# Splitting the squares of the forgetting heads' norms and moving the work around them

## The chip, the cores and the metric

One NeuronCore of a Trainium2 chip runs the whole program. TensorE (PE in the profile; PEld is its weight load) multiplies, ScalarE (ACT) evaluates functions, VectorE (DVE) and GpSimd (POOL) do elementwise work, SyncE (SP) starts most transfers. Each engine takes its instructions in order from its own queue and waits on semaphores. The metric is the device time of one execution in microseconds (us); less is better.

## What is computed

One layer on 512 tokens of width 1024 in float32: three attention branches (retention, forgetting attention, memory attention), each projected, gated and added, then an output projection and a mixture of experts. The change lies in the forgetting branch ("fox"), 16 heads of 64:

```python
log_f = jax.nn.log_sigmoid((ff + b_forget[l]).astype(jnp.float32))
fo = forgetting_attention(rms_norm(heads(fq, FOX_HEADS), fox_q_norm[l]),
                          rms_norm(heads(fk, FOX_HEADS), fox_k_norm[l]),
                          heads(fv, FOX_HEADS), log_f)
y_fox = fo.reshape(b, s, FOX_WIDTH) @ w_o_fox[l]
...
def rms_norm(x, gain):
    y = xf * lax.rsqrt(jnp.mean(xf * xf, axis=-1, keepdims=True) + EPS)
...
    cum = jnp.cumsum(log_f, axis=1).transpose(0, 2, 1)
    def block(args):        # 128 queries against all keys
        logits = (jnp.einsum('bhqd,bhkd->bhqk', qi, kh).astype(jnp.float32) * scale
                  + ci[..., None] - cum[:, :, None, :])
        logits = jnp.where(key_pos[None, :] <= q_pos[:, None], logits, -jnp.inf)
        p = jax.nn.softmax(logits, axis=-1).astype(v.dtype)
        return jnp.einsum('bhqk,bhkd->bhqd', p, vh)
```

## The kernel before

**Chunks, quarters, slots.** The mixing half is a stream of weight chunks of 128 x 1024 (`CHUNKS`): eight for v (`fv`), then `fq` and `fk` of each pair of heads, with `ff` (the forget gate's logits) after the first pair, then eight for the fox gate (`g_fox`), eight for the output projection (`o_fox`), and so on. Each chunk is used in four quarters of six fp32r matmuls (L579), and each quarter is a slot. A weight chunk is split ahead of use into a rounded high part (ScalarE, `split_hi`, L861 `w_split`) and the remainder (VectorE, `split_lo`, L1223), two chunks ahead (`AHEAD`); the split of a chunk stands at the first quarter, directly after `after_chunk` of the chunk just finished.

**The table of steps.** `schedule()` assigns every other step to a slot, and every engine walks the slots in that order; no engine reorders. For each pair of heads: two norms (one for q, one for k); four score steps for query blocks of 128, with 128, 256, 384 and 512 keys, two slots apart; a scaling of the probabilities one slot after each score; a transposition ("turn") of them two slots after it; and, nine slots after the first score, the weighted sum of v (`fox_pv`). The last pair's score steps are three slots apart.

**One score step.** TensorE: q times k for both heads (L673, fp32, 64 rows each), then a bias matmul per head that adds the running sum of log gates (L676, `pick_r`, 128 rows, fp32r). VectorE: adds the mask and takes the minimum (L1390). ScalarE: the exponential with its sum (L861, `work<-work,stat`). VectorE: reciprocal of the sum (L1402) and scaling (L1403). TensorE: turns (L587). ScalarE: evicts the turned tiles (`big<-ps`). TensorE: `fox_pv` (L693).

**One norm.** When the chunk of q or k is done, ScalarE squares the tile from PSUM, then VectorE copies it with its gain (L1294, waiting for the square). TensorE averages the squares in fp32 (L653, one 128x128 matrix, which the profile shows as two instructions). ScalarE makes the seed of the reciprocal root (three activations), GpSimd refines it and multiplies (L1657 to L1677, five operations). There is one buffer for the seed, so a seed waits until the norm ahead of it is refined. The copies, q and k have two buffers each.

**The log gates.** After chunk `ff` ScalarE takes the logarithm; VectorE sums it along the tokens and splits the sum (L1301 to L1308).

**The gates.** Sigmoid needs another function table than exponential and logarithm. So the first `LATE_GATES` = 3 tiles of the fox gate are copied raw, and when the next gate tile comes, ScalarE loads the table and makes the three sigmoids and its own.

## Time and profile before

| | |
|---|---|
| median of 3 runs | 1251.67 us (1248.17 to 1252.32) |
| profiled execution | 1251.33 us, its span 1249.5 us |
| TensorE busy, share of the span | 1194.9 us, 96% |
| VectorE | 739.3 us, 59% |
| ScalarE | 670.3 us, 54% |
| GpSimd | 322.6 us, 26% |
| granted TensorE clock, mean | 0.986 of full |

The chain that ended last is 87% TensorE. The fox heads' stage runs from 56 us (chunk `fq` 0) to 279 us (the last weighted sum); the fox gate's chunks lie in its last part. Matmul records are pipelined, so their own lengths overlap: the distance between two starts is what a piece takes.

### The profile page before, as it was taken

The numbers are of one execution on the slowest core, as the hardware profiler recorded it, in microseconds if no ns is written. First come the engines' busy times: TensorE is split into PE (matmuls) and PEld (weight loads), VectorE is DVE, ScalarE is ACT, GpSimd is POOL, SyncE is SP. The second block draws the span as 40 slices with busy tenths as digits, with TensorE's granted clock in tenths as the row PEclk, the third lists the DMA queues.
The fourth block names the chain that finished last, engine by engine and source line by source line (L and its number), as shares of the span: only waits on it lengthen the run. The fifth ranks groups of instructions, "written<-read, shape, count | busy, mean of one in ns | idle before, by whom it ended". The sixth has DMA issues, their size and how long they took to land.

```text
span 1249.5 us, 16581 instructions
## 1 busy us (share of the span) xinstructions
PE 1194.9 (96%) x5559; PEld 950.0 (76%) x5559; DVE 739.3 (59%) x1045; ACT 670.3 (54%) x1030; POOL 322.6 (26%) x278
## 2 busy tenths in 40 slices
PE   7999999989999999999999999999968999999995
PEld 5876666668888777778888777778857888888884
DVE  4756556532323465543555554345366999999994
ACT  5456666642122244344535445633254888888884
POOL 3066546300002254342104353000000222232221
PEclk9999999999999999999999999999969999999998
DMA  6221111113223222223224521124375999999992
GB/s 237 97 71 51 52 51 51 35 51 102 92 94 109 89 89 76 77 84 118 89 97 136 168 84 51 51 80 163 106 269 195 361 388 390 386 382 384 384 386 28
DMA packets 57081, 193.84 MB, mean 155 GB/s; under 512 B 9338, under 2 KB 10106, under 8 KB 56896
## 3 DMA queue, kind: packets, MB, share of 16 engines
q1 hardware_dynamic: 51648, 183.14, 40.3%
q0 software_dynamic: 5088, 9.74, 3.4%
q8 instruction: 35, 0.57, 0.2%
q10 hardware_dynamic: 288, 0.21, 0.1%
q14 instruction: 22, 0.18, 0.0%
HBM read 189.09 MB, written 12.58 MB: 161 GB/s over the span
## 4 chain that ended last, share of the span: by engine, by line
PE 87%; ACT 3%; DVE 3%; POOL 2%; issue 2%; DMA 2%; POOLq 0%; ACTq 0%; SPq 0%; DVEq 0%
PE ps L579 40%; PE ps L794 20%; PE ps L572 11%; PE ps L673 2%; ACT work L861 2%; PE ps L587 2%; PE ps L693 2%; PE ps L720 1%; PE ps L707 1%; PE ps L676 1%; PE ps L782 1%; PE ps L745 1%; PE ps L653 1%; PE ps L557 1%; PE ps L733 1%
## 5 line engine op out<-in xcount | busy, mean ns | idle before, releaser
L579 PE MATMUL ps<-h_split,w_split 128*128 128x512 f32 x1752 | 443.8, 404 | 0.0
L579 PEld LDWEIGHTS ps<-h_split,w_split 128*128 128x128 f32 x1752 | 325.0, 188 | 88.7 <-issue 23.4
L1223 DVE TENSOR_TENSOR w_split<-big,w_split 128x1024 fp32r<-128x1024 f32 x137 | 190.3, 1390 | 166.9 <-ACT w_split L861 165.9
L794 PE MATMUL ps<-h_split,o_split 128*128 128x512 f32 x1152 | 272.5, 394 | 6.2 <-DVE h_split L1487 4.8
L794 PEld LDWEIGHTS ps<-h_split,o_split 128*128 128x128 f32 x1152 | 214.7, 189 | 50.6 <-DVE h_split L1487 5.3
L861 ACT ACTIVATE h_split<-big 128x1024 fp32r<-128x1024 f32 (+1 forms) x200 | 206.5, 1044 | 67.8 <-PE ps L794 34.9
L1487 DVE TENSOR_TENSOR h_split<-big,h_split 128x1024 fp32r<-128x1024 f32 x192 | 229.1, 1221 | 18.5 <-ACT h_split L861 14.0
L861 ACT ACTIVATE w_split<-big 128x1024 fp32r<-128x1024 f32 x137 | 144.2, 1054 | 111.7 <-PE ps L579 57.2
L579 PE MATMUL ps<-o_split,w_split 128*128 128x512 f32 (+1 forms) x768 | 156.7, 363 | 1.1 <-DVE work L1294 0.9
L579 PEld LDWEIGHTS ps<-o_split,w_split 128*128 128x128 f32 x768 | 131.0, 188 | 23.8 <-issue 1.9
L861 ACT ACTIVATE work<-ps 128x512 f32<-128x512 f32 (+1 forms) x96 | 51.3, 540 | 122.8 <-PE ps L579 41.4
L1657 POOL TENSOR_TENSOR work<-work 128x512 f32<-128x512 f32 (+1 forms) x29 | 35.0, 1208 | 275.4 <-ACT work L861 275.4
L572 PE MATMUL ps<-w_split,h_split 128*128 128x512 f32 x336 | 77.7, 390 | 0.0
L572 PE MATMUL ps<-w_split,o_split 128*128 128x512 f32 x288 | 68.6, 399 | 9.2 <-DVE w_split L1223 9.0
L572 PEld LDWEIGHTS ps<-w_split,h_split 128*128 128x128 f32 x336 | 62.8, 188 | 12.9
L861 ACT ACTIVATE big<-ps 128x512 f32<-128x512 f32 (+3 forms) x102 | 46.1, 485 | 48.3 <-PE ps L579 31.5
L572 PEld LDWEIGHTS ps<-w_split,o_split 128*128 128x128 f32 x288 | 55.1, 193 | 21.1 <-DVE w_split L1223 9.6
L861 ACT ACTIVATE work<-work,stat 128x128 f32<-128x128 f32 (+3 forms) x64 | 35.6, 557 | 49.6 <-DVE stat L1390 38.8
L861 ACT ACTIVATE o_split<-ps 128x512 fp32r<-128x512 f32 x66 | 37.3, 592 | 43.0 <-PE ps L693 21.5
L1726 POOL COPY row_i<-rows_i 128x1 int32 (+1 forms) x16 | 5.7, 358 | 186.8 <-DVE rows_i L1580 164.1
L1745 POOL DMA_INDIRECT out_x<-work,out_i x15 | 24.0, 1598 | 94.6 <-ACT work L861 94.6
L1390 DVE CUSTOM_DVE_ANT_0 work<-ps,work 128x128 f32<-128x128 f32 (+3 forms) x64 | 28.7, 485 | 30.2 <-PE ps L676 30.2
(212 smaller groups left out, 1209.8 us busy)
## 6 DMA issues: line engine op xcount, KB each, us to landing
big<-in_experts SPq DMA_DIRECT2D x192, 512.0 KB, 6.6
big<-in_w SPq DMA_DIRECT2D x137, 512.0 KB, 3.3
big<-in_xT SPq DMA_DIRECT2D x4, 512.0 KB, 7.0
big<-in_x SPq DMA_DIRECT2D x1, 2048.0 KB, 7.9
out_x<-big SPq DMA_DIRECT2D x4, 512.0 KB, 4.0
h<-big SPq DMA_DIRECT2D x4, 512.0 KB, 7.3
work<-in_decay POOLq DMA_DIRECT2D x4, 256.0 KB, 3.0
big<-in_memT SPq DMA_DIRECT2D x1, 1024.0 KB, 5.6
```

The lines of the kernel that those rows point to most:

```text
L572: last = mm(ps[:, bank, :], x[:, a, 2 * kp + kk, tt * P:(tt + 1) * P], w[:, kk * 512:(kk + 1) * 512], start=(kp == 0 and kk == 0 and n == ...
L579: last = mm(out, w[:, k * P:(k + 1) * P], x[:, a, k, :], start=(k == 0 and n == 0), stop=(k == KT - 1 and n == 2))
L587: last = nc.tensor.transpose(ps[:, TURN + n % 2, k * P:(k + 1) * P], (prob if n < soft["mem", 0] else mem_p)[:, n % 2, k * P:(k + 1) * P], ...
L673: mm(ps[:, SCORE + e, 0:P * (r + 1)], fox_q[rows, pair % 2, r * P:(r + 1) * P], fox_k[rows, pair % 2, 0:P * (r + 1)], start=True, stop=False)
L693: last = mm(ps[FOX_DIM * e:FOX_DIM * (e + 1), PV, k * P:], fv[:, k, head * FOX_DIM:(head + 1) * FOX_DIM], fox_pt[:, e, k, k * P:], start=( ...
L794: last = mm(ps[:, first_bank + half, :], x[:, a, kk, :], w[:, half * 512:(half + 1) * 512], start=(kk == 0 and n == 0), stop=(kk == depth ...
L861: return nc.scalar.activation(out, in_, func, **kw)
L1223: nc.vector.tensor_tensor(w_split[:, 1, c % SPLIT, :], raw[:, c % RAW, :], f(w_split[:, 0, c % SPLIT, :]), ALU.subtract).then_inc(lo_ready, 1)
L1390: nc.vector.tensor_tensor_reduce(logits[:, j % 2, 0:w], ps[:, SCORE + j % 2, 0:w], mask_w[:, S - w:S], 1.0, 3.0e38, ALU.add, ALU.min, stat ...
L1487: V.tensor_tensor(ew_split[:, 1, k % E_SPLIT, :], e_raw[slot], f(ew_split[:, 0, k % E_SPLIT, :]), ALU.subtract).then_inc(e_lo, 1)
L1657: link(tt_(t, v, r, ALU.mult))
L1745: nc.gpsimd.indirect_dma_start(dram["out"], row(out_i[:, 0:1], 0), y_rows, None, bounds_check=S - 1, oob_is_err=False, compute_op=ALU.add) ...
```

## The change

- The squares of q and k are split on VectorE in a step of its own, `fox_sq`: a cast to fp32r and a subtraction, into `sq_r`. TensorE then averages both parts with two fp32r matmuls. `norm` stands two slots behind `fox_sq`.
- VectorE's copy of q and k waits for the chunk, and ScalarE's square waits for the copy; it was the other way round. TensorE waits for both before it writes the tile's bank again.
- The copies, `fox_q` and `fox_k` get three buffers (the third copy uses `rot2`).
- All score steps of a pair come eight slots later.
- From the second chunk of the fox heads to the last gate chunk both halves of a weight split stand at the second quarter of a chunk, not at the first.
- The bias matmuls of a score step use 64 rows each; `pick_r` and the split running sum are laid out twice for that.
- `LATE_GATES` is 6.

```diff
-LATE_GATES = 3
+LATE_GATES = 6
...
-        put(base + 8 * p + 5 + late, "norm", 2 * p)
-        put(base + 8 * p + 9 + late, "norm", 2 * p + 1)
+        for half in range(2):
+            put(base + 8 * p + 5 + 4 * half + late, "fox_sq", 2 * p + half)
+            put(base + 8 * p + 7 + 4 * half + late, "norm", 2 * p + half)
         step = 3 if p == PAIRS - 1 else 2
-        first = base + 8 * p + 18
+        first = base + 8 * p + 26
...
+        def split_quarter(c):
+
+            return 1 if FIRST["fq"] < c < FIRST["o_fox"] else 0
...
+                    if CHUNKS[tiles[t - 2]][0] in ("fq", "fk"):
+                        pe.wait_ge(sq_ready, squares_by(*norm_of_chunk(*CHUNKS[tiles[t - 2]])))
...
-                            pe.wait_ge(sq_ready, squares_by(j, 0))
+                            pe.wait_ge(fox_sq, j + 1)
...
-                            if j in FOX_NORMS:
-                                last = mm(ps[:, STAT, :], avg[:, 0, :], sq[:, j % 2, :], start=True, stop=True)
-                                continue
                             for a in range(2):
-                                last = mm(ps[:, STAT, 0:width], avg_r[:, 1, :], sq_r[:, a, e, 0:width],
+                                last = mm(ps[:, STAT, 0:width], avg_r[:, 0 if j in FOX_NORMS else 1, :],
+                                          sq_r[:, a, 1 if j in FOX_NORMS else e, 0:width],
...
-                            mm(ps[:, SCORE + e, 0:P * (r + 1)], pick_r[:, head + e:head + e + 1].to_broadcast([P, P]),
-                               cum_r[:, 0:P * (r + 1)], start=False, stop=True).then_inc(sc_done, 1)
+                            rows = slice(FOX_DIM * e, FOX_DIM * (e + 1))
+                            mm(ps[:, SCORE + e, 0:P * (r + 1)], pick_r[rows, head + e:head + e + 1].to_broadcast([FOX_DIM, P]),
+                               cum_r[rows, 0:P * (r + 1)], start=False, stop=True).then_inc(sc_done, 1)
...
                 if slot % 4 == 0:
                     if c:
                         after_chunk(c - 1)
-                    if c > 1 and c + AHEAD < len(CHUNKS):
-                        split_hi(c + AHEAD)
+                if slot % 4 == split_quarter(c) and c > 1 and c + AHEAD < len(CHUNKS):
+                    split_hi(c + AHEAD)
...
-                    dve.wait_ge(sq_ready, squares_by(n, e))
-                    if n >= 2 and n in FOX_NORMS:
-                        dve.wait_ge(normed, normed_by["norm", n - 2])
+                    if n in FOX_NORMS:
+                        dve.wait_ge(w_used, c + 1)
+                    else:
+                        dve.wait_ge(sq_ready, squares_by(n, e))
+                    if n >= 3 and n in FOX_NORMS:
+                        dve.wait_ge(normed, normed_by["norm", n - 3])
...
-                    if c + AHEAD < len(CHUNKS):
-                        split_lo(c + AHEAD)
+                if slot % 4 == split_quarter(c) and c + AHEAD < len(CHUNKS):
+                    split_lo(c + AHEAD)
...
+                    elif what == "fox_sq":
+                        dve.wait_ge(sq_ready, squares_by(j, 0))
+                        if j:
+                            dve.wait_ge(stat_ready, sum_no["norm", j - 1] + 1)
+                        link(nc.vector.tensor_copy(sq_r[:, 0, 1, :], sq[:, j % 2, :]))
+                        nc.vector.tensor_tensor(sq_r[:, 1, 1, :], sq[:, j % 2, :], f(sq_r[:, 0, 1, :]),
+                                                ALU.subtract).then_inc(fox_sq, 1)
```

The change moves instructions in three places. First VectorE at the 256-wide score step of a pair; names after "waits" are semaphores, `hi_ready` counts ScalarE's halves of the weight splits, `prob_ready` its exponentials. Before:

```order
L1294 TENSOR_SCALAR work<-ps,gains 128x512 [waits normed,sq_ready]
L1223 TENSOR_TENSOR w_split<-big,w_split 128x1024 [waits hi_ready]
L1390 ISA work,stat<-ps,work 128x256 [waits prob_ready,sc_done]
L1390 ISA stat 128x1
...
L1402 RECIPROCAL stat<-stat 128x1 [waits prob_ready]
L1403 TENSOR_SCALAR work<-work,stat 128x256 [waits dve_chain]
```

and in the change:

```order
L1312 TENSOR_SCALAR work<-ps,gains 128x512 [waits normed,w_used]
L1419 ISA work,stat<-ps,work 128x256 [waits prob_ready,sc_done]
L1419 ISA stat 128x1
...
L1238 TENSOR_TENSOR w_split<-big,w_split 128x1024 [waits hi_ready]
L1431 RECIPROCAL stat<-stat 128x1 [waits prob_ready]
L1432 TENSOR_SCALAR work<-work,stat 128x256 [waits dve_chain]
...
L1404 CAST sq_r<-work 128x512 [waits stat_ready,sq_ready]
L1405 TENSOR_TENSOR sq_r<-work,sq_r 128x512 [waits dve_chain]
```

The weight split has moved from ahead of the reductions to between them and the scaling, and the split of the squares follows the scaling; the 512-wide step has the same order.

Second ScalarE at the same step: the square (`work<-ps`), the split, the exponentials (`work,stat`), the evictions (`big<-ps`). Before:

```order
L861 ACTIVATE work<-ps 128x512 [waits stat_ready,w_used]
L861 ACTIVATE w_split<-big 128x1024 [waits w_used,landed1]
L861 ACTIVATE work,stat<-work,stat 128x256 [waits turned,sc_read] x2
L861 ACTIVATE big<-ps 128x128 [waits pv_done,turned] x2
L861 ACTIVATE work<-ps,cst 128x512 [waits stat_ready,normed]
```

and in the change:

```order
L872 ACTIVATE work<-ps 128x512 [waits fox_sq,tile_dve]
L872 ACTIVATE work,stat<-work,stat 128x256 [waits turned,sc_read] x2
L872 ACTIVATE big<-ps 128x128 [waits pv_done,turned] x2
L872 ACTIVATE w_split<-big 128x1024 [waits w_used,landed1]
L872 ACTIVATE work,stat<-work,stat 128x384 [waits turned,sc_read] x2
```

The split has moved behind two exponentials and two evictions.

Third VectorE at the log gates, early in the stage. Before:

```order
L1301 MEMSET work 16x512 [waits gate_log]
...
L1308 TENSOR_TENSOR sq_r<-work,sq_r 16x512 [waits dve_chain]
L1223 TENSOR_TENSOR w_split<-big,w_split 128x1024 [waits hi_ready]
L1294 TENSOR_SCALAR work<-ps,gains 128x512 [waits normed,sq_ready]
L1223 TENSOR_TENSOR w_split<-big,w_split 128x1024 [waits hi_ready]
L1390 ISA work,stat<-ps,work 128x128 [waits sc_done]
```

and in the change:

```order
L1319 MEMSET work 16x512 [waits gate_log]
...
L1330 TENSOR_TENSOR sq_r<-work,sq_r 16x512
L1238 TENSOR_TENSOR w_split<-big,w_split 128x1024 [waits hi_ready]
L1312 TENSOR_SCALAR rot2<-ps,gains 128x512 [waits w_used]
L1238 TENSOR_TENSOR w_split<-big,w_split 128x1024 [waits hi_ready]
L1404 CAST sq_r<-work 128x512 [waits stat_ready,sq_ready]
L1405 TENSOR_TENSOR sq_r<-work,sq_r 128x512 [waits dve_chain]
```

Behind the log gates the copy no longer waits for the square but the square for it, and the split of the third norm's squares (which TensorE's third average waits for) is queued behind two weight splits.

## Rows read from the trace of the kernel before

**Rows 1.** Stage table: us, busy time (instructions) per engine, clock, DMA; six pairs.

```profile
105.67:243.43 137.76, 135.94 (x685) 90.77 (x685) 83.30 (x225) 87.41 (x210) 74.25 (x60) 1.00 0.14 47
```

**Rows 2.** Waits, 70 to 260 us: who <- for whom: total us, times, longest.

```profile
PE ps L693 <- ACT big L861: 2.1, 7, 0.3
```

**Rows 3.** Timeline, TensorE: start us, us, engine line op, tiles, count [idle before].

```profile
113.56 0.50 PE L676 MATMUL ps<-sq_r,pick_r 128*128 128x256 f32 x2
...
115.49 1.02 PE L653 MATMUL ps<-work,avg 128*128 128x512 f32 x2
...
117.83 0.92 PE L673 MATMUL ps<-work 64*128 64x384 f32 x4
118.67 0.61 PE L676 MATMUL ps<-sq_r,pick_r 128*128 128x384 f32 x2
119.12 0.60 PE L587 MATMUL ps<-ident,work 128*128 128x128 f32 x4
...
123.48 0.73 PE L676 MATMUL ps<-sq_r,pick_r 128*128 128x512 f32 x2
...
129.15 1.06 PE L587 MATMUL ps<-ident,work 128*128 128x128 f32 x8
...
279.11 16.66 PE L579 MATMUL ps<-h_split,w_split 128*128 128x512 f32 x72
```

**Rows 4.** Timeline, VectorE: the first reductions of three score steps.

```profile
114.66 0.42 DVE L1390 CUSTOM_DVE_ANT_0 work<-ps,work 128x256 f32<-128x256 f32 x1
...
119.15 0.56 DVE L1390 CUSTOM_DVE_ANT_0 work<-ps,work 128x384 f32<-128x384 f32 x1 [2.35 <-PE ps L676]
...
124.44 0.68 DVE L1390 CUSTOM_DVE_ANT_0 work<-ps,work 128x512 f32<-128x512 f32 x1
```

**Rows 5.** Timeline, ScalarE: first exponential of two steps, and what follows their evictions.

```profile
115.12 0.51 ACT L861 ACTIVATE work<-work,stat 128x256 f32<-128x256 f32 x1 [1.64 <-DVE stat L1390]
...
116.61 0.69 ACT L861 ACTIVATE work<-ps,cst 128x512 f32<-128x512 f32 x1
...
125.16 0.72 ACT L861 ACTIVATE work<-work,stat 128x512 f32<-128x512 f32 x1 [2.13 <-DVE stat L1390]
...
127.33 0.68 ACT L861 ACTIVATE work<-ps,cst 128x512 f32<-128x512 f32 x1
```

**Rows 6.** Timelines of ScalarE, VectorE and TensorE at the last pair's last turn.

```profile
269.96 1.04 ACT L861 ACTIVATE w_split<-big 128x1024 fp32r<-128x1024 f32 x1
...
271.03 1.23 DVE L1223 TENSOR_TENSOR w_split<-big,w_split 128x1024 fp32r<-128x1024 f32 x1 [6.14 <-ACT w_split L861]
...
273.00 1.94 PE L587 MATMUL ps<-ident,work 128*128 128x128 f32 x8 [4.43 <-DVE work L1403]
```

**Rows 7.** Stage table as in rows 1, the time just behind that wait.

```profile
273.00:274.60 1.60, 1.60 (x9) 1.60 (x9) 0.45 (x1) 0.48 (x1) 0.00 (x0) 0.50 0.82 287
```

**Rows 8.** Timelines around the log gates: ScalarE's two seeds, VectorE, TensorE's third norm.

```profile
65.71 0.69 ACT L861 ACTIVATE work<-ps,cst 128x512 f32<-128x512 f32 x1 [2.09 <-PE ps L653]
...
74.80 0.69 ACT L861 ACTIVATE work<-ps,cst 128x512 f32<-128x512 f32 x1 [4.84 <-POOL work L1677]
...
79.63 0.48 DVE L1301 MEMSET work<- 16x512 f32 x1 [8.08 <-ACT work L861]
...
84.54 0.41 DVE L1307 CAST sq_r<-work 16x512 fp32r<-16x512 f32 x1
84.99 0.68 DVE L1308 TENSOR_TENSOR sq_r<-work,sq_r 16x512 fp32r<-16x512 f32 x1
85.70 1.22 DVE L1223 TENSOR_TENSOR w_split<-big,w_split 128x1024 fp32r<-128x1024 f32 x1
86.85 0.74 DVE L1294 TENSOR_SCALAR work<-ps,gains 128x512 f32<-128x512 f32 x1
...
82.71 1.02 PE L653 MATMUL ps<-work,avg 128*128 128x512 f32 x2
```

**Rows 9.** Line 1403, all scalings: count, ns shortest/median/longest, first and last start, forms.

```profile
L1403 DVE TENSOR_SCALAR work<-work,stat x64: 285/486/1253, 90.1 to 273.0; 128x128 f32<-128x128 f32 x16, 128x256 f32<-128x256 f32 x16, 128x384 f32<-128x384 f32 x16, 128x512 f32<-128x512 f32 x16
```

More of the change, by code:

```diff
@@ L226, in mixing_and_experts @@
         fox_raw = carve(1024).rearrange("p (b s) -> p b s", b=2)
-        fox_q = carve(1024).rearrange("p (b s) -> p b s", b=2)
-        fox_k = carve(1024).rearrange("p (b s) -> p b s", b=2)
+        fox_q = carve(1536).rearrange("p (b s) -> p b s", b=3)
+        fox_k = carve(1536).rearrange("p (b s) -> p b s", b=3)
         logits = carve(1024).rearrange("p (b s) -> p b s", b=2)
@@ L248, in mixing_and_experts, with fox_raw_at @@
         rot2 = sb("rot2", [P, 512])
+        def fox_raw_at(n):
+            return rot2[:] if n % 3 == 2 else fox_raw[:, n % 3, :]
         ident = sb("ident", [P, P])
@@ L334, in mixing_and_experts @@
         ret_sq, ret_gated = sem("ret_sq"), sem("ret_gated")
-        sq_hi, sq_lo = sem("sq_hi"), sem("sq_lo")
+        sq_hi, sq_lo, fox_sq = sem("sq_hi"), sem("sq_lo"), sem("fox_sq")
         merge_done = sem("merge_done")
@@ L403, in norm_io @@
                 p = n // 2
-                return [fox_raw[:, n % 2, :]], [(fox_q if n % 2 == 0 else fox_k)[:, p % 2, :]], S
+                return [fox_raw_at(n)], [(fox_q if n % 2 == 0 else fox_k)[:, p % 3, :]], S
             if n in RET_NORMS:
@@ L672, in _ @@
                             rows = slice(FOX_DIM * e, FOX_DIM * (e + 1))
-                            mm(ps[:, SCORE + e, 0:P * (r + 1)], fox_q[rows, pair % 2, r * P:(r + 1) * P],
-                               fox_k[rows, pair % 2, 0:P * (r + 1)], start=True, stop=False)
+                            mm(ps[:, SCORE + e, 0:P * (r + 1)], fox_q[rows, pair % 3, r * P:(r + 1) * P],
+                               fox_k[rows, pair % 3, 0:P * (r + 1)], start=True, stop=False)
                         for e in range(2):
-                            mm(ps[:, SCORE + e, 0:P * (r + 1)], pick_r[:, head + e:head + e + 1].to_broadcast([P, P]),
-                               cum_r[:, 0:P * (r + 1)], start=False, stop=True).then_inc(sc_done, 1)
+                            rows = slice(FOX_DIM * e, FOX_DIM * (e + 1))
+                            mm(ps[:, SCORE + e, 0:P * (r + 1)], pick_r[rows, head + e:head + e + 1].to_broadcast([FOX_DIM, P]),
+                               cum_r[rows, 0:P * (r + 1)], start=False, stop=True).then_inc(sc_done, 1)
                     elif what == "fox_turn":
@@ L940, in after_chunk @@
                     n, e = norm_of_chunk(kind, i)
-                    act.wait_ge(w_used, c + 1)
-                    if n in FOX_NORMS and n < 2:
+                    if n in FOX_NORMS:
+                        act.wait_ge(tile_dve, count_before(READ_BY_DVE, c + 1))
+                    else:
+                        act.wait_ge(w_used, c + 1)
+                    if n in FOX_NORMS and n >= 2:
+                        act.wait_ge(fox_sq, n - 1)
+                    elif n in FOX_NORMS:
                         act.wait_ge(x_sum, KT)
@@ L947, in after_chunk @@
                     else:
-                        act.wait_ge(stat_ready, sum_no["norm", n - 2 if n in FOX_NORMS else n - 1] + 1)
+                        act.wait_ge(stat_ready, sum_no["norm", n - 1] + 1)
                     width = M if kind == "mk" else S
@@ L1285, in after_chunk @@
                     n, e = norm_of_chunk(kind, i)
-                    dve.wait_ge(sq_ready, squares_by(n, e))
-                    if n >= 2 and n in FOX_NORMS:
-                        dve.wait_ge(normed, normed_by["norm", n - 2])
+                    if n in FOX_NORMS:
+                        dve.wait_ge(w_used, c + 1)
+                    else:
+                        dve.wait_ge(sq_ready, squares_by(n, e))
+                    if n >= 3 and n in FOX_NORMS:
+                        dve.wait_ge(normed, normed_by["norm", n - 3])
                     elif n not in FOX_NORMS:
                         dve.wait_ge(normed, normed_by["norm", n - 2])
-                    dst = fox_raw[:, n % 2, :] if n in FOX_NORMS else mem_raw[:, n % 2, e, 0:M if kind == "mk" else S]
+                    dst = fox_raw_at(n) if n in FOX_NORMS else mem_raw[:, n % 2, e, 0:M if kind == "mk" else S]
                     g = {"fq": G_FQ, "fk": G_FK, "mq": G_MQ + e, "mk": G_MK + e}[kind]
@@ L1305, in after_chunk @@
                     nc.vector.tensor_tensor(pick_r[:], ident[:, 0:FOX_HEADS], ident[:, 32:32 + FOX_HEADS], ALU.add)
+                    link(nc.vector.tensor_tensor(stat[:], ident[:, 64:64 + FOX_HEADS], ident[:, 96:96 + FOX_HEADS], ALU.add))
+                    nc.vector.tensor_tensor(pick_r[:], f(pick_r[:]), stat[:], ALU.add)
                     link(nc.vector.tensor_scalar(cum_r, mask_w, 0.0, None, ALU.mult))
                     link(nc.vector.tensor_copy(cum_r[0:FOX_HEADS, :], cum))
-                    nc.vector.tensor_tensor(cum_r[32:32 + FOX_HEADS, :], cum, f(cum_r[0:FOX_HEADS, :]),
+                    nc.vector.tensor_copy(cum_r[64:64 + FOX_HEADS, :], cum)
+                    nc.vector.tensor_tensor(cum_r[32:32 + FOX_HEADS, :], cum, f(cum_r[0:FOX_HEADS, :]), ALU.subtract)
+                    nc.vector.tensor_tensor(cum_r[96:96 + FOX_HEADS, :], cum, f(cum_r[0:FOX_HEADS, :]),
                                             ALU.subtract).then_inc(cum_ready, 1)
@@ L1669, in refine @@
                     pool.wait_ge(tile_dve, count_before(READ_BY_DVE, chunk_of_norm(n) + 1))
-                if n in FOX_NORMS and n >= 4:
-                    pool.wait_ge(sc_done, 8 * (n // 2 - 1))
+                if n in FOX_NORMS and n >= 6:
+                    pool.wait_ge(sc_done, 8 * (n // 2 - 2))
                 if n == MK_NORMS[0]:
```

## The prediction

> **What bounds the kernel now.** I read the stage table first: over six head pairs, 105.67 to 243.43 us, TensorE is busy 135.94 of 137.76 us at full clock [rows 1], while VectorE and ScalarE are busy about 60% each. So TensorE sets the stage, and a change pays there only by taking work from TensorE or by making it wait less. The wait list then says where it waits: seven times 0.3 us ahead of the weighted sum (PV), 2.1 us in all [rows 2]. In TensorE's timeline [rows 3] the reader is to see how one pair is laid: projection quarters (six fp32r matmuls), scores, transposes ("turns") of the probabilities two quarters later, and two norm averages. Last I read VectorE and ScalarE beside it [rows 4, 5], because a turn can start only when VectorE has scaled the probabilities that ScalarE's exponential left.
>
> The sum is made against the profiled execution: 1251.33 us, span 1249.5. The median of the runs is 1251.67, 0.3 us above it, which is nothing here.
>
> **What TensorE saves.** *Norm averages.* From 115.49 a norm and one quarter take 2.34 us; a quarter alone is 1.39 (twelve in 16.66) [rows 3]. So an fp32 average costs 0.9. Now it is two fp32r matmuls of 512 columns, a sixth of a quarter each, 0.46 together. Saved 0.42 x 16 = 6.7 us (6 to 8).
> *Score bias.* The two bias matmuls of a score step take 0.45 us at 384 columns (118.67 to 119.12) [rows 3]. They become two half-height ones, each on the 64 rows of its head, as the q-k matmuls ahead of them already are: those take 0.84 us at 384 columns (117.83 to 118.67) for eight passes, where eight passes in a row, each 384/512 of a quarter's sixth, would take 1.4. So two heads do run beside each other, though not wholly. Bounds: nothing, or half of 0.45 in each of 32 steps, 7 us. I take 0.14 each, 4.4 us.
> The Trainium skill (TensorEngine Tiling, Key Properties) says that row tiles run in parallel and that changing the tiling mode drains the array. By it this edit would give half and a drain besides, about 7 us; the row on the q-k matmuls agrees with the first half.
> *Waits that go.* PV's 2.1 us [rows 2]: the second norm now stands in the quarter ahead of PV and covers it, if nothing else is late there. And one larger one, which tells most about this change: near the end of the stage TensorE stands still 4.43 us until 273.00, for the scaling [rows 6]. There the split of a later weight chunk lies, on ScalarE and VectorE, between the last pair's exponentials and their scaling; ScalarE came to it at 269.96, VectorE's half ran at 271.03, and the turn could start 3.04 us after ScalarE began the split. Then the clock was 0.50 for 1.6 us and lower after, costing about 1.4 us more [rows 7]. In the change the last pair is scaled ahead of the split there and the six sigmoids come behind it: 5.8 us saved. The three further sigmoids, about 0.7 us each like the 512-wide read in [rows 8], have four quarters of cover after the last PV: nothing (0 to 2).
> Together 6.7 + 4.4 + 2.1 + 5.8 = 19.0 us.
>
> **What the moved splits cost.** The diff moves both halves of a weight split from the first quarter of a chunk to its second, and this is the step on which I rest. In the old order the split ran while TensorE was still in the first quarter, ahead of the scores. Now, as the order of ScalarE shows, it stands behind two exponentials and two evictions; VectorE's half waits for it, and the scaling stands behind that. What happened once at 273.00 then happens twice a pair.
> *256-wide step*, from the start of its bias matmuls (113.56): the turn came 5.56 us later (119.12); the norm in between moves away (0.9) and the bias matmuls shrink (0.3), so TensorE is there at 4.4. The chain: reduction after 0.48 (118.67 to 119.15) [rows 3, 4], exponential 0.46 later, two exponentials and two evictions 1.49 [rows 4, 5], so the split begins at 2.43, and 3.04 later the turn can start: 5.4 (0.1 shorter scaling). TensorE waits 1.0, and 0.2 for the second head: 1.2.
> *512-wide step*, from 123.48: the turn came at 5.67 (129.15), now at 4.5. The chain: 0.55 (0.48 at 384 columns), then 0.72, then 2.17 [rows 4, 5], split at 3.44, turn at 6.5: a wait of 2.0, with the second head 2.2.
> *PV.* VectorE then still has the rounding of a square and its remainder, 0.41 + 0.68 [rows 8], with gaps 1.15, ahead of the next pair's reductions; reductions, exponentials and the evictions that PV needs are about 2.5 (the 256-wide row's 0.46 + 1.49, wider evictions). TensorE has a turn, a quarter and a norm meanwhile, 2.3. So PV waits 1.3, and 0.7 where no square is left to split.
> Five pairs have all of it, 4.7 each; pairs 5 and 6 have 4.1: 31.7 us. The last pair has three quarters between steps, and its chains fit. Bounds: 60% and 130% of it, 19 to 41.
> The other new waits hide: TensorE asks for both the copy and the square of a chunk two chunks back, a chunk's time after they are done; VectorE's copy waits for a norm three back, which the third buffer lets be early.
>
> **What the start costs.** The first norm is two quarters later and 0.42 shorter, so ScalarE's second seed, which waited for GpSimd until 74.80, comes 2.4 us later, and with it the forget gate's logarithms and the 6.07 us that VectorE spends on their running sum (79.63 to 85.70) [rows 8]. There the change adds two 16-column adds, a cast and a subtraction, 1.4. VectorE is free at 85.7 + 2.4 + 1.4 = 89.5. Before, the third norm needed nothing of that: ScalarE squared straight from PSUM. Now it waits for VectorE's copy, which is queued behind the running sum: split 1.22, copy 0.74, square 0.69 (as the 512-wide read), ScalarE's split 1.04, VectorE's 1.22, cast and remainder 1.09 [rows 6, 8], with gaps 6.0. The average can start at 95.5. TensorE had it at 82.71; with two quarters more, two shorter norms and 0.7 of waiting at the second norm it stands there at 85.4 to 86, having no scores to do until later. A wait of 9.5, 1.4 for the clock afterwards as at 273.00, and that 0.7. Then norms come each 5.9 us while seed to seed took 9.1 (65.71 to 74.80) [rows 8]: the fifth norm and the first turns are late by 1 to 5, I take 3.4. Start: 15 us (9 to 18).
>
> **Sum.** 1251.3 - 19.0 + 31.7 + 15 = 1279 us.
>
> **Rivals.** *Hidden (faster).* If the chain through the split is no longer than TensorE's cover, 4.4 us at 256 and 4.5 at 512, no turn waits, and if VectorE's running sum also ends before TensorE is there, only the saving is left: 1232 us. For it: nowhere in six pairs does TensorE wait for a scaling now [rows 2]. Against it: the chain is 5.4 and 6.5 by rows, and 273.00 shows it whole.
> *Half.* One of the two costs is there: pairs alone give 1264, the start alone 1247; both at their lower bounds give 1260. It is the case if ScalarE's and VectorE's operations overlap more than their starts in [rows 4, 5] show.
> *Locked (slower still).* Scaling takes 285 ns at its shortest and 1253 at its longest, for 64 of them in four widths [rows 9]. GpSimd's refinement follows each seed, so the 512-wide scaling, now late, can fall into it: up to 0.8 us in each of seven pairs. If a wait of 2 to 3 us there also lowers the clock, another 1 us each. 1285 to 1300 us.
> The Trainium skill (SBUF, Who interferes with whom) has the reason: casts and scalings in the two-port mode and GpSimd take a shared port pair as a lock for the whole instruction. It speaks against this change, which adds 16 such casts, and gives this rival; [rows 9] agree with it.
> *Not what it says.* A score whose bias matmuls in half height still run one after the other: 4 us more than the sum, inside the range.
>
> **How the numbers follow.** The forecast, 1266 to 1287, 0.60; locked, 0.14; half, 1247 to 1266, 0.14; hidden, 1232, 0.10; anything else, 0.02. The range 1258 to 1293 leaves out hidden, the lower part of half and the top of locked, under 0.2 in all. A measurement of this kernel can tell about 0.3%, 3.8 us. Faster by more: 0.11. Within: 0.04. Slower by more: 0.85.
>
> **What would show it.** In the profile after, TensorE's transposes should have idle time ended by VectorE's scaling, 1 us at the 256-wide and 2 us at the 512-wide step in seven pairs, and ScalarE's weight split should stand right behind two evictions. Ahead of the third norm TensorE should stand still 8 to 11 us behind the split of the squares. The wait at the last pair should be gone. The norm should cost 0.46. The prediction is wrong if TensorE waits nowhere for the scaling, if the third norm comes without a long wait, or if the waits that go are worth more than those that come.

## The result, and the profile after

| | before | after |
|---|---|---|
| median | 1251.99 us (1248.17 to 1252.51) | 1294.36 us (1293.36 to 1296.55) |
| ratio, 95% interval | | 1.0345 (1.0328 to 1.0362) |
| span of the profiled execution | 1249.5 us | 1290.9 us |
| granted TensorE clock, mean | 0.986 | 0.973 |

The change costs 42 us. Slower was forecast, by 28; the time lies 1.4 us outside the forecast's range, in that of the rival *locked* (1285 to 1300).

Nearly all of it, 40.9 of the 41.4 us between the two spans, is in the fox stage. The two rows are that stage, from the first matmul of chunk `fq` 0 to the first of `o_fox`, before and after (us; busy time and instructions of TensorE, its weight load, VectorE, ScalarE, GpSimd; clock; DMA share; GB/s).

```profile
56.43:295.61 239.18, 231.51 (x1114) 161.29 (x1112) 129.10 (x314) 136.93 (x306) 102.68 (x80) 0.99 0.17 57
```

```profile
56.58:336.63 280.05, 234.15 (x1114) 166.18 (x1112) 151.33 (x349) 138.14 (x309) 102.90 (x80) 0.93 0.14 47
```

Three things can make the stage longer: more work, more idle time, or the same work at a lower clock. Idle is the stretch less TensorE's busy time. The lost clock I add up over 56 equal slices of the stage, busy time times one minus the granted clock: 1.1 us before, 14.0 after. What is left of the busy time is the work at full clock. The forecast's terms, sorted in the same way:

| us | before | after | measured change | forecast |
|---|---|---|---|---|
| TensorE's work at full clock | 230.4 | 220.1 | -10.3 | -11.1 |
| idle | 7.7 | 45.9 | +38.2 | +38.8 |
| lost clock | 1.1 | 14.0 | +12.9 | 0 |
| sum | 239.2 | 280.0 | +40.8 | +27.7 |

(Forecast work: 6.7 + 4.4. Idle: 31.7 + 13.6 - 2.1 - 4.4. Clock: 1.4 at the start, less 1.4 at the last pair.) In sum the waits came out as large as forecast, and the miss is the clock behind them. But the waits are not made as the forecast made them. TensorE's waits after, 55 to 325 us (who waits for whom: total us, times, longest):

```profile
PE ps L599 <- DVE work L1432: 31.3, 14, 3.6
PE ps L665 <- DVE sq_r L1405: 13.9, 4, 7.7
PE ps L704 <- ACT big L872: 0.3, 1, 0.3
```

The turns (L599) wait for the scaling (L1432), the norms (L665) for the split squares (L1405); the weighted sums' 2.1 us [rows 2] are 0.3. TensorE's timeline in one pair, against [rows 3]:

```profile
181.28 0.87 PE L599 MATMUL ps<-ident,work 128*128 128x128 f32 x4 [1.17 <-DVE work L1432]
...
183.37 0.62 PE L665 MATMUL ps<-sq_r,avg_r 128*128 128x512 f32 x2
183.83 1.56 PE L591 MATMUL ps<-h_split,w_split 128*128 128x512 f32 x6
185.31 1.13 PE L683 MATMUL ps<-work 64*128 64x512 f32 x4
185.87 0.80 PE L687 MATMUL ps<-sq_r,pick_r 64*128 64x512 f32 x2
...
194.35 1.94 PE L599 MATMUL ps<-ident,work 128*128 128x128 f32 x8 [3.62 <-DVE work L1432]
195.94 2.40 PE L591 MATMUL ps<-h_split,w_split 128*128 128x512 f32 x6
198.18 0.62 PE L665 MATMUL ps<-sq_r,avg_r 128*128 128x512 f32 x2
```

The 256-wide turn waits 1.17 us, the 512-wide one 3.62, and four other pairs show the same within 0.02 us. Behind the long wait a turn and a quarter take 3.83 us (194.35 to 198.18). The stage table says why: the clock is at its lower level, 1.2 GHz, and back at 2.4 only in part of the second stretch.

```profile
194.35:195.90 1.55, 1.55 (x8) 1.55 (x9) 1.51 (x4) 0.00 (x0) 0.00 (x0) 0.50 0.67 256
195.90:198.18 2.28, 2.28 (x9) 1.86 (x7) 1.18 (x8) 1.85 (x6) 0.00 (x0) 0.63 0.00 0
```

And why 3.62: VectorE's and then GpSimd's timeline at the 512-wide step.

```profile
190.69 2.10 DVE L1238 TENSOR_TENSOR w_split<-big,w_split 128x1024 fp32r<-128x1024 f32 x1 [2.68 <-ACT w_split L872]
...
192.91 1.29 DVE L1432 TENSOR_SCALAR work<-work,stat 128x512 f32<-128x512 f32 x1
...
194.31 0.49 DVE L1432 TENSOR_SCALAR work<-work,stat 128x512 f32<-128x512 f32 x1
```

```profile
190.45 1.26 POOL L1692 TENSOR_TENSOR work<-work 128x512 f32<-128x512 f32 x1
191.80 2.12 POOL L1706 TENSOR_TENSOR work<-work 128x512 f32<-128x512 f32 x1
```

The order is as forecast: VectorE's weight split waits for ScalarE's, and the scaling stands behind it. But beside GpSimd the split takes 2.10 us instead of 1.23 [rows 6], and the first scaling 1.29 (the longest before was 1.25 [rows 9]), where the second, when GpSimd is done, takes 0.49.

In the seventh pair no norm is left, and GpSimd stands still (VectorE has no more squares to split, either). VectorE's split and TensorE's 512-wide turn there:

```profile
298.88 1.23 DVE L1238 TENSOR_TENSOR w_split<-big,w_split 128x1024 fp32r<-128x1024 f32 x1 [2.67 <-ACT w_split L872]
...
300.85 1.22 PE L599 MATMUL ps<-ident,work 128*128 128x128 f32 x8 [1.94 <-DVE work L1432]
```

The split takes 1.23 us again and the turn waits 1.94. The clock behind that wait is full (1.00 from 300.85 to 302.00).

The start, TensorE's second and third norm [rows 8], and the last pair's turn [rows 6], which now follows its quarters without a wait:

```profile
76.58 0.70 PE L665 MATMUL ps<-sq_r,avg_r 128*128 128x512 f32 x2 [3.01 <-DVE sq_r L1405]
95.88 1.19 PE L665 MATMUL ps<-sq_r,avg_r 128*128 128x512 f32 x2 [7.68 <-DVE sq_r L1405]
...
326.12 1.03 PE L599 MATMUL ps<-ident,work 128*128 128x128 f32 x8
```

### The profile page after: what moved, and what is told of

Its sections match the earlier page's. It is cut to its first block, busy times and chain, and to the rows that moved or that the text cites. A ratio compares the mean times of both kernels' runs of the same rounds, so it can differ in the third digit from the quotient of the medians.

```text
span 1290.9 us, 16648 instructions
## 1 busy us (share of the span) xinstructions
PE 1197.9 (93%) x5559; PEld 954.8 (74%) x5559; DVE 763.2 (59%) x1081; ACT 672.6 (52%) x1033; POOL 324.0 (25%) x278
## 4 chain that ended last, share of the span: by engine, by line
PE 81%; DVE 6%; ACT 4%; issue 3%; POOL 2%; DMA 2%; POOLq 0%; ACTq 0%; SPq 0%; DVEq 0%
PE ps L591 36%; PE ps L805 19%; PE ps L584 11%; DVE w_split L1238 2%; PE ps L599 2%; ACT work L872 2%; ACT w_split L872 2%; PE ps L704 1%; PE ps L731 1%; PE ps L718 1%; PE ps L665 1%; PE ps L683 1%; PE ps L793 1%; PE ps L756 1%; DVE work L1432 1%
## 5 line engine op out<-in xcount | busy, mean ns | idle before, releaser
L591 PE MATMUL ps<-h_split,w_split 128*128 128x512 f32 x1752 | 445.4, 406 | 0.0
L591 PEld LDWEIGHTS ps<-h_split,w_split 128*128 128x128 f32 x1752 | 331.6, 192 | 84.6 <-issue 15.7
L1238 DVE TENSOR_TENSOR w_split<-big,w_split 128x1024 fp32r<-128x1024 f32 x137 | 199.0, 1454 | 200.3 <-ACT w_split L872 200.1
L591 PE MATMUL ps<-o_split,w_split 128*128 128x512 f32 (+1 forms) x768 | 156.8, 363 | 1.2 <-DVE work L1312 0.9
L591 PEld LDWEIGHTS ps<-o_split,w_split 128*128 128x128 f32 x768 | 130.8, 188 | 24.3 <-issue 2.4
L584 PEld LDWEIGHTS ps<-w_split,h_split 128*128 128x128 f32 x336 | 62.8, 188 | 12.9
L599 PE MATMUL ps<-ident,work 128*128 128x128 f32 x192 | 36.9, 317 | 33.4 <-DVE work L1432 33.0
L872 ACT ACTIVATE big<-ps 128x512 f32<-128x512 f32 (+3 forms) x102 | 45.9, 485 | 34.4 <-PE ps L591 20.0
L599 PEld LDWEIGHTS ps<-ident,work 128*128 128x128 f32 x192 | 24.8, 159 | 49.0 <-issue 46.3
```

What stands on the lines that cost most here:

```text
L584: last = mm(ps[:, bank, :], x[:, a, 2 * kp + kk, tt * P:(tt + 1) * P], w[:, kk * 512:(kk + 1) * 512], start=(kp == 0 and kk == 0 and n == ...
L591: last = mm(out, w[:, k * P:(k + 1) * P], x[:, a, k, :], start=(k == 0 and n == 0), stop=(k == KT - 1 and n == 2))
L599: last = nc.tensor.transpose(ps[:, TURN + n % 2, k * P:(k + 1) * P], (prob if n < soft["mem", 0] else mem_p)[:, n % 2, k * P:(k + 1) * P], ...
L872: return nc.scalar.activation(out, in_, func, **kw)
L1238: nc.vector.tensor_tensor(w_split[:, 1, c % SPLIT, :], raw[:, c % RAW, :], f(w_split[:, 0, c % SPLIT, :]), ALU.subtract).then_inc(lo_ready, 1)
```

## The experiments

Ratios are times the kernel before, with their 95% intervals. Line numbers shift by a few in each kernel; tiles and neighbours tell which step a row is.

### One part at a time: where the weight split stands

**The change with the split at the first quarter again.**

```diff
-            return 1 if FIRST["fq"] < c < FIRST["o_fox"] else 0
+            return 0
```

> The change with one part undone: both halves of a weight split stand again at the first quarter of a chunk. Theory (the moved split makes the waits): the transposes no longer wait for the scaling (31.3 us of waits go, longest left under 0.5) and the clock no longer falls to 0.50 behind them (some 11 us); the waits ahead of the early norms (13.9 us) stay. 1250 to 1258 us. Rival (VectorE's added squares and the new order of copy and square make the waits): VectorE is as late as now, only the reductions wait in place of the scalings; 1280 us or more.

Measured 1283.5 us, 1.026 (1.0236 to 1.0284). My theory, that the split's place is nearly all of it, fell; the time is in the rival's range. TensorE's waits have changed their name more than their size (39.0 us in all, 45.5 in the change):

```profile
PE ps L683 <- DVE stat L1419: 15.2, 12, 1.8
PE ps L665 <- DVE sq_r L1405: 12.5, 4, 6.1
PE ps L599 <- DVE work L1432: 5.5, 9, 1.5
PE ps L599 <- ACT big L872: 4.6, 6, 0.8
```

The scores (L683) now wait for the reductions (L1419) ahead of them. VectorE's timeline there:

```profile
183.84 2.35 DVE L1238 TENSOR_TENSOR w_split<-big,w_split 128x1024 fp32r<-128x1024 f32 x1 [2.59 <-ACT w_split L872]
...
186.12 0.68 DVE L1419 CUSTOM_DVE_ANT_0 work<-ps,work 128x512 f32<-128x512 f32 x1
```

The split is stretched here too, to 2.35 us.

**The kernel before with the split at the second quarter.** The reverse: both halves of the split moved in the same chunks, nothing else.

```diff
+                if slot % 4 == split_quarter(c) and c > 1 and c + AHEAD < len(CHUNKS):
+                    split_hi(c + AHEAD)
...
+                if slot % 4 == split_quarter(c) and c + AHEAD < len(CHUNKS):
+                    split_lo(c + AHEAD)
```

> The kernel before with that one part of the change alone: both halves of a weight split in the fox heads' stage stand at the second quarter. Theory: the 512-wide transposes wait for the scaling in seven pairs, 0.8 to 2.5 us each (the norm of 0.9 us still stands in their cover), the 256-wide ones 0 to 0.5, and the 4.4 us wait of the last pair goes: 1252 to 1268 us. Rival: no new waits, the last pair's wait goes: 1245 to 1247 us.

Measured 1262.95 us, 1.0101 (1.008 to 1.0123): 12 us, in the theory's range. That is net of the last pair's 4.4 us wait, which went (1.3 us came at its weighted sum). In a pair the 512-wide turn (L591) waits twice, once for each head, 0.68 and 1.04 us, and the 256-wide one not at all:

```profile
183.08 0.63 PE L591 MATMUL ps<-ident,work 128*128 128x128 f32 x4 [0.68 <-DVE work L1407]
184.74 0.63 PE L591 MATMUL ps<-ident,work 128*128 128x128 f32 x4 [1.04 <-DVE work L1407]
```

The second of these waits is GpSimd's in part: its refinement has begun, and the second head's scaling takes 1.56 us, the first head's 0.49.

**The square ahead of VectorE's copy, in the change.** ScalarE waits for the chunk and VectorE's copy for the square, as before.

```diff
-                    if n in FOX_NORMS:
-                        act.wait_ge(tile_dve, count_before(READ_BY_DVE, c + 1))
-                    else:
-                        act.wait_ge(w_used, c + 1)
+                    act.wait_ge(w_used, c + 1)
...
+                    dve.wait_ge(sq_ready, squares_by(n, e))
```

> The change with another part undone: ScalarE squares straight from PSUM when the chunk is done, and VectorE's copy waits for the square, as before. Theory: only the start is touched; the wait ahead of the third norm falls from 7.7 us by 1 to 2, and a pair still takes 27.5 us: 1290 to 1294 us. Rival: the pairs become shorter by 1 us or more each, 1285 us or less.

Measured 1297.4 us, 1.0376 (1.0355 to 1.0397). The norms' waits fell from 13.9 to 9.5 us (the longest from 7.7 to 3.5), the turns' rose from 31.3 to 35.0. The time is 3 us above the change and above both ranges: in sum the waits are no longer, but 19.7 us of clock are lost in the stage, not 14.0. The order of copy and square is not the cause of the pairs' loss.

### GpSimd's refinement

**The change without it.** GpSimd's multiplication alone is left of its five operations in a fox norm.

```diff
-                link(tt_(t, v, r, ALU.mult))
...
+                if not (st[0] == "norm" and st[1] in FOX_NORMS):
+                    link(tt_(t, v, r, ALU.mult))
...
```

> The change with GpSimd's four refining operations left out in the 16 fox norms (the seed of the reciprocal root is used as it is), so that GpSimd runs one operation per norm, not five. Theory (the 512-wide wait is 3.6 us and not the 2.2 of the plain chain because VectorE's half of the split takes 2.1 us and the scaling 1.3 us where GpSimd runs): these take 1.2 and 0.5, the wait falls to 1.9 to 2.3 us in each pair, and the waits at the second, fourth and fifth norm go; 1268 to 1282 us, the lower end if the clock then stays at full speed. Rival (GpSimd has nothing to do with it): the split still takes 2.1 us and the wait stays at 3.6; 1285 us or more.

Measured 1268.1 us (one run): 26 less, of which 19.0 are idle time of TensorE and 7.3 lost clock. GpSimd's multiplication, some 5 us earlier now, no longer meets the split or the scaling either. VectorE's split and scaling at the 512-wide step are back at 1.23 and 0.49 us, and the turn waits 1.94:

```profile
173.65 1.23 DVE L1238 TENSOR_TENSOR w_split<-big,w_split 128x1024 fp32r<-128x1024 f32 x1 [2.68 <-ACT w_split L872]
...
174.98 0.49 DVE L1432 TENSOR_SCALAR work<-work,stat 128x512 f32<-128x512 f32 x1
```

```profile
175.61 1.22 PE L599 MATMUL ps<-ident,work 128*128 128x128 f32 x8 [1.94 <-DVE work L1432]
```

That is the forecast's 2.0, and the 1.94 of the changed kernel's seventh pair. The forecast's rows were those of undisturbed operations. The others of its waits are smaller here than forecast: the 256-wide turn's 0.57 to 0.59 us in six pairs, the weighted sum's up to 0.67, the norms' 6.1 in all.

Leaving the refinement out also makes the chain from norm to norm shorter. At the start the two effects aren't separated, but for the second norm: its wait falls from 3.01 to 0.53 us, and VectorE's three operations ahead of it are 2.47 us shorter.

**Both: no refinement, split at the first quarter.** The edits of the first and the fourth kernel together.

```diff
-            return 1 if FIRST["fq"] < c < FIRST["o_fox"] else 0
+            return 0
...
+                if not (st[0] == "norm" and st[1] in FOX_NORMS):
```

> The changed kernel with both halves of a weight split back at a chunk's first quarter (1283.5 us by itself) and, as well, without GpSimd's four refining operations in the forgetting heads' norms (part of the reciprocal root is left out). Theory A: in both places of the split it is GpSimd's refinement, running beside VectorE's splits and scalings, that makes VectorE late, and the place of the split alone is small: 1245 to 1260 us, TensorE's wait for the reductions falls from 15.2 us to under 5. Rival B: with the split at the first quarter it is the order of the queues (the square behind VectorE's copy, the split of the squares ahead of the weight split) that makes the reductions late, whatever GpSimd does: 1270 us or more, the wait for the reductions stays over 10 us.

Measured 1255.7 us, 1.0037 (1.0021 to 1.0053), in theory A's range. The wait for the reductions, 15.2 us with the refinement, is 4.4:

```profile
PE ps L665 <- DVE sq_r L1405: 6.1, 2, 5.6
...
PE ps L683 <- DVE stat L1419: 4.4, 8, 0.7
```

The four kernels make a square, and its sides nearly add:

| us | split at the second quarter | at the first | difference |
|---|---|---|---|
| with the refinement | 1294.4 | 1283.5 | 10.9 |
| without | 1268.1 | 1255.7 | 12.4 |
| difference | 26.3 | 27.8 | |

In the changed kernel the split's place costs 11 to 12 us with the refinement or without; in the kernel before it was 12 net. GpSimd's refinement costs 26 to 28 in either place.

### The start

**The running sum of the log gates later,** 6 and 10 quarters behind its chunk, in two parts.

```diff
+    put(base + 18, "cum", 0)
+    put(base + 22, "cum", 1)
...
-                    cum = fox_k[0:FOX_HEADS, 1, :]
+                        cum = fox_k[0:FOX_HEADS, 2, :]
```

> The changed kernel with VectorE's running sum of the log gates moved from the end of its chunk to two steps of its own, 6 and 10 quarters later, still ahead of the first scores. Theory A (the start, as forecast): the third norm waits because the copy it now needs is queued behind the running sum; its wait of 7.7 us falls to under 2 and the clock is not lowered there: 1280 to 1287 us. Rival B: the refinement of the norms, one after the other, sets the start, and the wait only comes later, at the fourth or fifth norm or at the first scores: 1290 to 1296 us.

Measured 1285.6 us, 1.027 (1.0252 to 1.0287): 9 less. The third norm's 7.68 us have fallen to 2.04, but what is left at the norms is not small (the fourth now waits 3.04):

```profile
PE ps L601 <- DVE work L1436: 32.5, 15, 4.1
PE ps L667 <- DVE sq_r L1392: 9.7, 5, 3.0
```

### The clock, by itself

**Work in the waits.** Matmuls whose results are overwritten, put where TensorE waits anyway.

```diff
+                            for _ in range({1: 8, 2: 24, 4: 6}.get(j, 0)):
+                                mm(ps[:, STAT, :], avg_r[:, 0, :], h_split[:, 0, 0, :], start=True, stop=True)
                             pe.wait_ge(fox_sq, j + 1)
...
+                        if j % 8 == 6 and j < 54:
+                            for _ in range(10):
+                                mm(ps[:, TURN + j % 2, :], avg_r[:, 0, :], h_split[:, 0, 0, :], start=True, stop=True)
                         pe.wait_ge(prob_scaled, j + 1)
```

> The changed kernel with 98 matmuls more, whose results are overwritten: ahead of the waits for the second, third and fifth norm (8, 24, 6 of them) and for the turn of the 512-wide step in six pairs (10 each), all shorter by their distance in a quarter (0.24 us each) than the wait that they stand in. No wait of the chain is taken away. Theory A: 14.0 us of the forgetting heads' stage is TensorE working at the lower clock behind its long waits; with work in the waits most of it goes and the kernel, with more work, is faster: 1280 to 1287 us, clock 0.980 or more. Rival B: the lower clock has another cause, or slows only work that has slack: 1292 us or more, clock 0.975 or less.

Measured 1286.4 us, 1.028 (1.0258 to 1.0303): 98 matmuls more, some 24 us of work, and 8 us less time. TensorE at the same place of a pair, and the stage table behind the turn:

```profile
159.67 2.60 PE L697 MATMUL ps<-h_split,avg_r 128*128 128x512 f32 x10
163.30 1.31 PE L599 MATMUL ps<-ident,work 128*128 128x128 f32 x8 [1.02 <-DVE work L1437]
...
165.83 0.63 PE L667 MATMUL ps<-sq_r,avg_r 128*128 128x512 f32 x2
167.13 1.19 PE L709 MATMUL ps<-big 128*64 128x128 f32 x10 [0.68 <-ACT big L877]
```

```profile
163.30:165.80 2.50, 2.47 (x14) 2.04 (x15) 2.08 (x9) 0.65 (x3) 0.00 (x0) 1.00 0.48 170
```

The scaling still comes when it came, but the clock is full; over the stage 1.6 us of clock are lost instead of 14.0. A turn and a quarter take 2.53 us (163.30 to 165.83) instead of 3.83. Part of it is given back: the weighted sum, now earlier, waits 0.68 us for its evictions. So the lower clock had hidden that wait.

### What undoes the loss

**The split at the third quarter, behind the scaling.**

```diff
-            return 1 if FIRST["fq"] < c < FIRST["o_fox"] else 0
+            return 2 if FIRST["fq"] < c < FIRST["o_fox"] else 0
```

> The changed kernel with the weight splits at a chunk's third quarter: on ScalarE nothing changes its place by more than a step, on VectorE the weight split stands behind the scaling and the split of the squares, no longer ahead of them. Theory A: the turns wait for the scaling because VectorE's half of the weight split stands ahead of it; those waits (31.3 us) fall under 8, no clock is lost in the pairs, GpSimd then stretches work that nobody waits for: 1255 to 1270 us. Rival B: VectorE and GpSimd together have too much in a pair, wherever the split stands, and the waits move to the reductions or the norms as they did with the split at the first quarter: 1278 us or more.

Measured 1271.1 us, 1.0151 (1.0134 to 1.0168), 1 us above theory A's range. The turns' waits are 2.4 us instead of 31.3, as theory A had it; but 9.6 us of clock are still lost in the stage, and a new wait has taken part of their place:

```profile
PE ps L704 <- ACT big L872: 14.8, 7, 2.5
PE ps L665 <- DVE sq_r L1405: 11.2, 4, 7.8
PE ps L599 <- DVE work L1432: 2.4, 3, 1.0
```

The weighted sum (L704) needs the evictions of the 512-wide turn. On ScalarE they stand behind the next 128-wide exponentials, whose reductions now stand behind VectorE's split:

```profile
186.68 0.40 ACT L872 ACTIVATE work<-work,stat 128x128 f32<-128x128 f32 x1 [3.70 <-DVE stat L1419]
...
187.47 1.06 ACT L872 ACTIVATE big<-ps 128x512 f32<-128x512 f32 x2
```

**The same, with those evictions first and the running sum later.** All of the running sum that doesn't need the logarithms is done ahead of them.

```diff
+                todo = list(STEPS.get(slot, ()))
+                if any(st[0] == "fox_score" and fox_at(st[1])[1] == 0 for st in todo):
+                    todo.sort(key=lambda st: st[0] != "fox_turn")
```

> The changed kernel with the weight splits at the third quarter (1271.1 us by itself), ScalarE's evictions of the 512-wide turns ahead of the next 128-wide exponentials, and VectorE's running sum of the log gates in two steps behind the third norm, with all that doesn't depend on the logarithms done before. Theory A: the 14.8 us that the weighted sums waited for those evictions go, and with them some clock; the third norm's 7.8 us shrink to about 2 with the others of the start left: 1238 to 1252 us. Rival B: GpSimd stretches VectorE's split of the squares there (norms were already 1.1 us late), and the waits move to the norms: 1256 us or more.

Measured 1252.3 us, 1.0008 (0.9998 to 1.0019), 0.3 us above theory A's range: all that the change cost is undone, and nothing is won. What is left is at the norms and turns, 1.1 and 0.9 us in most pairs:

```profile
PE ps L667 <- DVE sq_r L1399: 9.2, 7, 2.2
PE ps L601 <- DVE work L1439: 6.8, 8, 1.0
```

**That, with each norm a quarter later.**

```diff
-            put(base + 8 * p + 7 + 4 * half + late, "norm", 2 * p + half)
+            put(base + 8 * p + 8 + 4 * half + late, "norm", 2 * p + half)
```

> The improved changed kernel (1252.3 us) with each norm one quarter later, so that GpSimd's refinement starts a quarter later against VectorE's scaling and split of the squares. Theory A: what is left of the waits there, 0.9 us at the 512-wide turn and 1.1 us at a norm in each pair, is GpSimd stretching those very operations, and goes: 1238 to 1246 us. Rival B: the stretching moves to the next operations in VectorE's queue (the weight split, the reductions) and the waits with it: 1250 us or more.

Measured 1267.7 us, 1.0137 (1.0122 to 1.0153): rival B. The split of the next weights now runs beside GpSimd and is stretched in its turn (2.30 us). Not all of the 15 us is that: the first score now waits 5.0 us for GpSimd's own, later, multiplication.

```profile
157.87 2.30 DVE L1243 TENSOR_TENSOR w_split<-big,w_split 128x1024 fp32r<-128x1024 f32 x1
```

### The gains, on the kernel before

**The half-height bias matmuls alone.**

```diff
+                            rows = slice(FOX_DIM * e, FOX_DIM * (e + 1))
...
+                               cum_r[rows, 0:P * (r + 1)], start=False, stop=True).then_inc(sc_done, 1)
```

> The kernel before with the half-height bias matmuls alone (and the second copy of the running sum that they need). Theory A: TensorE sets the stage there, so each of 32 score steps gives what its matmuls give, 0.2 to 0.27 us: 1242 to 1246 us. Rival B: a shorter score step only shifts the wait to the turn, which the cover of the quarters hid before: 1249 to 1252 us, with waits of the turns for the scaling.

Measured 1249.3 us, 0.998 (0.9968 to 0.9991): rival B's range, but not by its way, as the turns wait 5.1 us and before it was 4.7. TensorE's work at full clock is 7.3 us less (223.1 instead of 230.4), theory A's gain. But the running sum has become 2.4 us longer with the second copy (8.5 us, before 6.1 [rows 8]), and the first score waits for it, at a place that showed no long wait before:

```profile
87.85 0.80 PE L673 MATMUL ps<-work 64*128 64x128 f32 x4 [3.04 <-issue]
```

Behind that wait the granted clock is 0.50. The row names no releaser; the next kernel, with a shorter running sum, supports that it is the running sum.

**With the running sum prepared ahead of the logarithms, and one split later.** The one split is that ahead of the last pair's scaling [rows 6].

```diff
+                    link(nc.vector.memset(ones_f[0:FOX_HEADS, :], 1.0))
...
+                    link(nc.vector.tensor_scalar(cum_r, mask_w, 0.0, None, ALU.mult))
                     dve.wait_ge(gate_log, 1)
...
+                if slot % 4 == (c == 29) and c + AHEAD < len(CHUNKS):
+                    split_lo(c + AHEAD)
```

> The kernel before with three things: the half-height bias matmuls; what VectorE's running sum of the log gates needs and what doesn't depend on them (the memset, the zeroing and the choosing columns) ahead of its wait for the logarithms; and one weight split, that of the chunk ahead of which the last pair's 512-wide scaling is queued, one quarter later. Theory A: in the half-height kernel (1249.3 us) the first score waited 3.04 us for the running sum and the last pair's turn 4.53 us for the scaling, and each lowered the clock; with both waits gone the gain in the pairs is left, 1234 to 1241 us. Rival B: the last pair's wait moves on to the weighted sum or the split one quarter late holds up the next chunk, and 1243 us or more is left.

Measured 1240.2 us, 0.9919 (0.9906 to 0.9932): the fastest of all, theory A. Its waits:

```profile
PE ps L694 <- ACT big L862: 3.8, 8, 1.4
PE ps L673 <- issue: 1.0, 1, 1.0
```

No clock is lost in its fox stage.

## Why the prediction was wrong

**Right: the sign, and most places.** The change is slower, TensorE waits at the turns and the norms that were named, and the last pair's 4.43 us are gone. The weighted sums, named as well, wait 0.3 us. A norm with the quarter behind it takes 1.94 us (183.37 to 185.31), 0.40 less than the 2.34 before [rows 3]; the forecast had 0.42. The third norm starts at 95.88 (forecast 95.5), and the norms' waits sum to 13.9 us (forecast 9.5 + 0.7 + 3.4 = 13.6). But they are spread otherwise, 3.01 at the second norm, where 0.7 was forecast, and 7.68 at the third, and the sum is partly luck: without GpSimd's refinement it is 6.1.

**The step that failed is the clock.** The forecast counted it once, 1.4 us behind the third norm, and put "another 1 us each" in the pairs into the rival *locked*, at 0.14. Measured, it is 12.9 us over the stage, nearly the whole miss there (13.1); the run with work in the waits shows that it is the waits that lower it. [Rows 7] had shown the price behind a 4.43 us wait. The sum should have carried that price, as an upper bound, to each wait of its own making. Not each wait pays it: behind the 3.6 us of five pairs the clock fell, behind the 1.94 us of the seventh it did not, and in the run without refinement it fell behind three of seven such waits.

**Right in sum, by luck: the moved splits.** 31.7 us were forecast for turns and weighted sums, and 31.6 measured (31.3 + 0.3), by errors that cancel. The 512-wide turn waits 3.62 us, not 2.2. From the bias matmuls to ScalarE's split it took 3.74 us (185.87 to 189.61; forecast 3.44), and from there to the turn 4.74 (forecast 3.04), of which VectorE's split took 0.87 and its scaling 0.80 more than undisturbed; TensorE itself came 0.4 later. The 256-wide turn's 1.17 us, forecast 1.2, hold some stretching too: without it they are 0.6. The weighted sum's 1.3 us did not come, since behind the long wait TensorE was slow enough to cover them; at full clock 0.68 appear. So undisturbed, the waits are smaller than forecast (20.4 us for turns and weighted sums in the run without refinement), and GpSimd made up the difference. *Locked* had the mechanism. It sized the scaling alone (0.8 us), and GpSimd also stretched the split, which [rows 9] could not show. The Trainium skill (SBUF, Who interferes with whom) adds that VectorE's operations with two inputs in SBUF contend with GpSimd's reads; the split is one, and its 2.10 us beside GpSimd against 1.23 without agrees.

**And the cause is shared.** The forecast put the pairs' loss on the split's new place. Alone that place costs 11 to 12 us. GpSimd's refinement costs more, 26 to 28. It was there before as well: the 129.10 us of VectorE before include some 20 us of stretching (an estimate: without refinement the changed kernel's VectorE was busy 128.6 us in the stage, with some 19 us of new work). After, by the same estimate, it is 23. So it hardly grew; it came to lie on operations for which TensorE waits. No run left it out of the kernel before; there it could cost at most the 8.8 us of idle time and lost clock in that stage.

**The savings.** TensorE's work fell 10.3 us, forecast 11.1. Of it the bias is 7.3, not 4.4: its upper bound. The Trainium skill (TensorEngine Tiling, Key Properties), by which the two halves run side by side, gave 7, and here the runs agree with it. For the norms that leaves 3.0 instead of 6.7, though 0.40 for each of 16 would be 6.4. Some 2.4 us of the rest stand behind the waits (an estimate): a turn that has waited takes 0.62 us to the next piece at 256 keys and, in the run without refinement, 0.98 at 512, where in the fastest kernel, without waits there, it takes 0.41 and 0.85; there are seven of each. The kernel before with only the split moved shows it too: its matmuls are the old ones, and by the same sum it has about 2 us more work.

## What to carry to other kernels

A wait on the engine that sets the time is priced with what follows it: ask what the clock was behind the nearest long wait in the trace, and carry that to each new one as an upper bound. Before a step of VectorE is moved, lay GpSimd's timeline beside it, not only the queue that it stands in: a split that takes 1.2 us alone took 2.1 to 2.4 here. And when a wait is removed, look who is next: the kernels that moved the split again traded one wait for another, and the fastest one takes only the gains that bring almost no new wait.

## What the runs showed that I had not expected

More work made the kernel faster: 98 idle-time matmuls saved 8 us. And the clock behind a wait is not told by the wait's length alone. In the kernel with the split at the third quarter, the weighted sums of two pairs waited 2.51 and 2.52 us; behind the one the clock was at its lower level, behind the other at full:

```profile
163.38:164.88 1.50, 1.50 (x10) 1.17 (x12) 0.00 (x0) 1.44 (x3) 0.00 (x0) 0.50 0.34 134
188.67:190.17 1.50, 1.50 (x14) 1.10 (x16) 0.00 (x0) 1.44 (x3) 0.00 (x0) 1.00 0.43 164
```

So a forecast can bound the price of such a wait, but not name it.
